# Each 2 MB load of an expert matrix issued as two transfers of 1 MB

## The edit

A helper `in_halves` issues the columns 0 to h and h to the end of a destination as two transfers on the same queue. Each adds 16 to the slot's semaphore, and TensorE's counts are doubled accordingly: it still waits for a matrix as a whole. The pieces of the special loads that count on the slot's semaphore are halved as well (1 MB into two of 512 KB).

```diff
+            def in_halves(dst, w, signal):
+
+                h = dst.shape[1] // 2
+                sp.dma_start(dst[:, 0:h], w[:, 0:h]).then_inc(signal, 16)
+                sp.dma_start(dst[:, h:], w[:, h:]).then_inc(signal, 16)
+
             def moe_load(u, expert):
 
                 part, _ = MOE_UNITS[u]
                 w = t_in["w_" + part][0, expert].rearrange("e (p k) c -> p (e k c)", p=P)
-                sp.dma_start(slot(PRE_UNITS + u), w).then_inc(S(f"moe_in{u % RING}"), 16)
+                in_halves(slot(PRE_UNITS + u), w, S(f"moe_in{u % RING}"))
...
                 def arrive(part, q):
                     u = MOE_UNITS.index((part, q))
-                    pe.wait_ge(*at(f"moe_in{u % RING}", it * 32 + 16 * (u // RING + 1)))
+                    pe.wait_ge(*at(f"moe_in{u % RING}", it * 64 + 32 * (u // RING + 1)))
```

More of the change, by code:

```diff
@@ L538, in split_load @@
                 sp.wait_ge(*at("out_mm", TT + 2))
-                sp.dma_start(dst[:, h:], w[:, h:]).then_inc(S(f"moe_in{RING - 1}"), 16)
+                in_halves(dst[:, h:], w[:, h:], S(f"moe_in{RING - 1}"))
             def last_load(expert):
@@ L544, in last_load @@
                 dst, h = slot(PRE_UNITS + 2 * RING - 1).rearrange("p (k c) -> p k c", k=4), D // 2
-                sp.dma_start(dst[:, :, 0:h], w[:, :, 0:h]).then_inc(S(f"moe_in{RING - 1}"), 16)
+                in_halves(dst[:, :, 0:h], w[:, :, 0:h], S(f"moe_in{RING - 1}"))
                 sp.dma_start(dst[:, :, h:], w[:, :, h:]).then_inc(S("moe_half"), 16)
@@ L597, in _ @@
             sp.wait_ge(*at("moe_g", 1))
-            sp.dma_start(dst[:, h:], w[:, h:]).then_inc(S(f"moe_in{RING % RING}"), 16)
+            in_halves(dst[:, h:], w[:, h:], S(f"moe_in{RING % RING}"))
             with sp.Fori(0, NB - 1) as b:
```

## What the kernel has to compute

```python
def hier_moe(x, w_group, b_group, w_expert, b_expert, w_gate, w_up, w_down):
    ...                       # top-1 group of 8, then top-2 experts within it
    def run_block(args):
        xb, e = args
        h = jax.nn.silu(xb @ w_gate[e]) * (xb @ w_up[e])     # w_gate, w_up: (64, 1024, 512)
        return h @ w_down[e]                                 # w_down: (64, 512, 1024)
    ...                       # each token: the gated sum of its two experts
```

## The kernel as it stood

| what | before |
|---|---|
| median time of the runs | 1483.11 us |
| profiled execution: its own time, its span | 1482.48 us, 1480.7 us |
| busy: TensorE matmul, VectorE, ScalarE | 1235.6, 496.0, 293.6 us |
| chain that ended last: transfers, TensorE | 53%, 44% of the span |
| of that, chain steps through the gate loads | 46% of the span |
| TensorE idle ahead of the gate and up products (line 1230) | 176.0 us |
| TensorE idle ahead of the down products (line 1259) | 33.6 us |
| whole 2 MB expert loads (up, gate, down) | 64, 63, 62 |
| median from issue to landing of those | 26.8, 26.0, 27.1 us |

### Profiler output for the unedited kernel

The page is one execution under the profiler, slowest core; times in us unless marked ns, Lnnn a source line. Parts: engine busy times, 40 slices in busy tenths (PEclk is TensorE's granted clock), DMA queues, the critical chain, the costliest instruction groups (busy, mean ns, idle before and its releaser), DMA issues.

```text
span 1480.7 us, 34399 instructions
## 1 busy us (share of the span) xinstructions
PE 1235.6 (83%) x15164; PEld 947.1 (64%) x15164; DVE 496.0 (33%) x1038; ACT 293.6 (20%) x740; POOL 53.2 (4%) x89
## 2 busy tenths in 40 slices
PE   9999977677767777686777786877799999999998
PEld 6566756556556556565555565655678687888854
DVE  1663222122121120221221202212278555566644
ACT  3433221012021120210111202101232222211100
POOL 4101000000000000000000000000010110000000
PEclk9999999899899997998999989989999999999999
DMA  9539999999999999999999999999993351555420
GB/s 343 193 140 380 381 428 428 428 428 428 428 429 428 429 428 429 428 429 428 429 428 428 428 428 429 428 428 428 408 336 114 128 184 59 171 171 170 171 85 29
DMA packets 79759, 493.01 MB, mean 333 GB/s; under 512 B 4924, under 2 KB 28696, under 8 KB 55144
## 3 DMA queue, kind: packets, MB, share of 16 engines
q1 hardware_dynamic: 77792, 486.69, 80.1%
q0 software_dynamic: 1520, 4.91, 1.1%
q10 hardware_dynamic: 408, 0.86, 0.2%
HBM read 491.39 MB, written 1.05 MB: 333 GB/s over the span
## 4 chain that ended last, share of the span: by engine, by line
DMA 53%; PE 44%; DVE 1%; issue 1%; ACT 0%; POOL 0%; SPq 0%; DVEq 0%; POOLq 0%
DMA ring<-in_w_gate_dram 46%; PE bank L1678 8%; PE bank L1230 6%; DMA ring<-in_w_down_dram 5%; PE bank L881 4%; PE bank L1725 4%; PE bank L1358 4%; PE bank L1043 2%; DMA ring<-in_w_up_dram 2%; PE bank L1544 1%; PE bank L805 1%; PE bank L1654 1%; PE bank L1407 1%; PE bank L781 1%; PE bank L1587 1%; PE bank L1624 1%
## 5 line engine op out<-in xcount | busy, mean ns | idle before, releaser
L1230 PE MATMUL bank<-ring,big 128*32 128x128 f32 x8192 | 302.6, 309 | 176.0 <-DMA ring<-in_w_gate_dram 117.6
L1230 PEld LDWEIGHTS bank<-ring,big 128*32 128x32 f32 x8192 | 261.3, 125 | 226.8 <-DMA ring<-in_w_gate_dram 89.0
L2592 DVE TENSOR_TENSOR big<-big,bank 128x128 f32<-128x128 f32 x64 | 24.1, 376 | 498.5 <-PE bank L1230 498.5
L1259 PE MATMUL bank<-ring,big 128*32 128x256 f32 x1536 | 101.0, 406 | 33.6 <-DMA ring<-in_w_down_dram 33.1
L1982 ACT ACTIVATE big<-bank 32x256 f32<-32x256 f32 x96 | 35.9, 374 | 388.9 <-PE bank L1259 387.7
L2604 DVE COPY big<-bank 32x256 f32<-32x256 f32 x96 | 40.5, 422 | 195.7 <-PE bank L1259 194.2
L1259 PEld LDWEIGHTS bank<-ring,big 128*32 128x32 f32 x1536 | 50.3, 114 | 65.0 <-issue 28.3
L1245 PEld LDWEIGHTS bank<-aux,c 128*128 128x128 f32 x512 | 65.5, 200 | 15.0 <-issue 15.0
L1245 PE MATMUL bank<-aux,c 128*128 x512 | 74.3, 290 | 0.0
L881 PE MATMUL bank<-ring,xT 128*128 128x512 f32 (+1 forms) x160 | 67.9, 563 | 0.2 <-DVE xT L2231 0.2
L1205 PE MATMUL bank<-big,xn 128*128 128x128 f32 x512 | 65.1, 288 | 0.0
(11 more groups left out here) (482 smaller groups left out, 1691.3 us busy)
## 6 DMA issues: line engine op xcount, KB each, us to landing
ring<-in_w_up_dram SPq DMA_DIRECT2D x64, 2048.0 KB, 26.8
ring<-in_w_gate_dram SPq DMA_DIRECT2D x63, 2048.0 KB, 26.0
ring<-in_w_down_dram SPq DMA_DIRECT2D x62, 2048.0 KB, 27.1
ring<-in_w_gate_up_dram SPq DMA_DIRECT2D x22, 1024.0 KB, 7.7
ring<-in_w_down_dram SPq DMA_DIRECT2D x14, 1024.0 KB, 6.9
ring<-in_w_in_dram SPq DMA_DIRECT2D x12, 1024.0 KB, 14.8
ring<-in_w_in_dram SPq DMA_DIRECT2D x3, 2048.0 KB, 25.1
ring<-in_w_out_dram SPq DMA_DIRECT2D x2, 2048.0 KB, 18.5
```

What stands on the lines that cost most here:

```text
L1230: i = pe.matmul(dst[TOK * j:TOK * (j + 1), 0:P], xg[:, k, TOK * q:TOK * (q + 1)], w[:, k, j * P:(j + 1) * P], start=(k == 0), stop=(k == K ...
L1259: i = pe.matmul(bank[6 + q % 2][TOK * m:TOK * (m + 1), 0:SEQ], hT[:, q % 2, TOK * k:TOK * (k + 1)], w[:, k, SEQ * m:SEQ * (m + 1)], start= ...
```

## Forecast, written ahead of the run

Transfers were taken to pace the experts' loop, so any load cost is added to the end: 0.07 us for packets plus something for ends, 0.085 us per load, 16 us in all, giving 1499 us, range 1487 to 1522.

## Timing with the edit

Slower: a run takes 0.95% more time than it did.

The changed kernel takes 1497.24 us, the median of 4 runs (1496.5 to 1497.88), beside 1482.97 us for the kernel before (4 runs, 1481.95 to 1483.47). The ratio is 1.0095, with a 95% interval of 1.0083 to 1.0107: 14.3 us slower.

A forecast was written before the change was run, and what follows sets the result against it.

The forecast's parts named there:

- The bound from smaller packets: Second block's first loads, 2 KB packets at about 387 GB/s: 2 MB take 5.42 us instead of 4.90, 0.52 us more.
- this reading: In the experts' loop, added packets carry all the cost: 9.3 ns each, 0.07 us per load, 14 us over 189 loads.
- the other one: In the experts' loop, the end of a transfer carries all the cost: 0.52 us per load, 98 us.
- a small share of time: Time that full-size packets leave unused in the loop, taken as speaking for packets carrying the cost; no size given.
- something for the ends: Allowance for transfer ends in the loop beside the packets' 0.07 us, making 0.085 us per load, 16 us.
- The way to the other side: In the loop, the slowdown of 2 KB packets vanishes well below 8 KB: 428 GB/s, 1483 us within 0.2%; same, 0.13.
- Nothing gained: In the loop, TensorE waits for both halves, slots free no earlier, and a five-load queue hides issuing twice: no gain.

## Review

### Why the prediction was right

- **What bounds the kernel.** The prediction held that the transfers pace the experts' loop, so that whatever a load costs the DMA engines comes out at the end. The loop took 13.1 of the 14.6 us that the profiled span gained, with the DMA engines busy throughout in both kernels, and the part behind the loop took 415.0 us before and 414.9 us after.
- **The main cause: twice as many data packets, at about 9.5 ns each per DMA engine.** A partition's row of 16 KB went as one packet and now goes as two of 8 KB, which is 8 more packets per engine and load. Between 300 and 900 us the rate fell from 428.5 to 421.9 GB/s (257.11 and 253.16 MB), so 2 MB take 0.076 us longer; over 189 whole loads that is 14.4 us, and 14.3 us were measured. Packets of 8 KB with the load left as a single transfer, on 159 of the loads, took 11.6 us more than the kernel before (1495.21 against 1483.63 us). With packets of 4 KB, again in one transfer, the kernel took 35.6 us more (1519.19 us): three times the added packets, three times the loss.
- **The bound from smaller packets.** The price was not seen on 8 KB packets beforehand; it was drawn from the second block's loads in 2 KB packets at about 387 GB/s, as 0.52 us per 2 MB, or 9.3 ns if packets carry it all. The runs put it at 9.5 ns for both 8 and 4 KB. The forecast chose this reading over the other one, that the end of a transfer carries the cost, because full-size packets leave a small share of time unused. The rows that it names don't show such a share (the engines read 1.01 busy), so the choice was right but thinly backed; the runs bear it out. The Trainium skill, "DMA: Bandwidth & Descriptors", section "Why small descriptors are slow (HBM only)", names a fixed cost of about 3 cycles per packet inside the DMA engine. The traces agree that there is a fixed cost per packet, but not on its size. If these are cycles of the 850 MHz that the Trainium skill, "DMA: Bandwidth & Descriptors", section "Where 436 GB/s comes from", gives for the fabric, 3 of them are 3.5 ns, an estimate; 9.5 ns were measured.
- **What was too cautious.** The rest of the bound, up to 98 us, was for the case that the end of a transfer carries the cost, and beside the packets' 0.07 us per load the forecast left "something for the ends": 0.085 us per load, 16 us. As far as the runs can tell, that term should have been zero. With each load as four transfers of 512 KB the kernel took 1518.59 us, with the same 4 KB packets in one transfer 1519.19 us: 477 more ends on each engine, and no loss. Without the term the sum gives the 14 us that were measured, and the range could have ended well below 1522 us. The Trainium skill, "DMA: Bandwidth & Descriptors", section "Anatomy of one DMA — SWDGE (gpsimd) path", calls the semaphore write itself "essentially free", of transfers that GpSimd issues; these two times, of transfers that SyncE issues into a full queue, agree.
- **The way to the other side.** The strongest doubt was that what slows 2 KB packets might vanish well below 8 KB, so that the time stays at 1483 us. It did not come true: each added packet of 8 KB costs 9.5 ns, as one of 4 KB does.
- **Nothing gained.** The prediction held that nothing is won back, since TensorE waits for both halves, and that issuing twice is hidden behind a queue of five loads. Both held for the time. But the issues themselves got longer, up to 4.25 us in place of 0.33 us (last section), which the prediction did not foresee.
- **The chances.** Slower was given 0.83. The time is 0.95% longer, clear of its interval. With a limit of 2% for slower, neither that nor the forecast of 1499 us (1.1%) would count, so the chance fits only a finer limit, such as the 0.2% within which the prediction's other side kept the time.

The traces' records of single packets put the cost into the packets' own time: 614.7 ns on average for 16 KB and 313.7 ns for 8 KB, so two of 8 KB last 12.7 ns longer than one of 16 KB, a little of which overlaps with the neighbours. Not settled is where in the path of a transfer it arises, in the engine or at the memory. Packets larger than 16 KB were not tried.

### What to carry to other kernels

Where a full DMA queue sets the pace, count packets, not transfers: cutting a row in two costs the DMA engine that carries it one more packet's price (here 9.5 ns), while cutting a load into more transfers with the same packets cost nothing. Cut a load only where a consumer can start on the first piece, and then so that rows stay whole where the consumer allows it; no run here tried that. Before splitting, look for a stretch of the same trace with smaller packets and a full queue: its rate prices the change.

### What the runs showed that was not expected

The issue of a transfer can itself take microseconds once many packets are queued, and then the chain of waits names the issuing engine. SyncE's own timeline at 500 us of the kernel before (start, duration, line):

```profile
501.17 0.33 SPq L530 DMA_DIRECT2D ring<-in_w_gate_dram  x1
504.35 0.33 SPq L530 DMA_DIRECT2D ring<-in_w_up_dram  x1
```

and after the change:

```profile
500.30 0.33 SPq L529 DMA_DIRECT2D ring<-in_w_down_dram  x1
500.73 3.77 SPq L530 DMA_DIRECT2D ring<-in_w_down_dram  x1
```

The second half's issue took 3.77 us. It is not the number of transfers alone that does this. With four pieces of 4 KB in one transfer per load, no more transfers are queued than before, and the issues are as long; with two pieces of 8 KB in one transfer they stay short:

```profile
498.48 4.85 SPq L534 DMA_DIRECT2D ring<-in_w_down_dram  x1
```

```profile
501.46 0.54 SPq L534 DMA_DIRECT2D ring<-in_w_down_dram  x1
```

Over the whole kernel, every issue of a whole load took 0.33 to 0.35 us before; the changed kernel's second pieces took up to 4.25 us, four pieces in one transfer up to 9.95 us, and two pieces in one transfer at most 0.67 us. With four transfers per load the page's chain by engine and line blames SyncE's issuing (SPq) for most of the span:

```profile
SPq 55%; PE 37%; issue 5%; DMA 1%; DVE 1%; ACT 0%; POOL 0%; DVEq 0%; POOLq 0%
SPq L536 53%; PE bank L1687 8%; PE bank L889 4%; PE bank L1734 4%; PE bank L1367 4%; SPq L532 2%; PE bank L1051 2%; PE bank L1553 1%; DMA ring<-in_w_gate_dram 1%; PE bank L1239 1%; PE bank L813 1%; PE bank L1663 1%; PE bank L1416 1%; PE bank L789 1%; PE bank L1596 1%
```

With the same packets in one transfer per load the chain has this share far lower:

```profile
PE 44%; DMA 37%; SPq 15%; DVE 1%; issue 1%; ACT 0%; POOL 0%; DVEq 0%; POOLq 0%
```

Yet the two kernels take the same time, 1518.59 and 1519.19 us, at the same 413 GB/s. So the issuing seems to wait there for a queue that is already full, and the 53% to be transfer time under another name; that is inferred from the equal times, and how much the queue holds was not measured.

The other point is what is left when the packets' price is taken off: 4.894 us per 2 MB less 8 x 9.5 ns is 4.82 us, which is 435 GB/s for 16 engines, an estimate from the rates above. The Trainium skill, "DMA: Bandwidth & Descriptors", section "Where 436 GB/s comes from", gives 435.2 GB/s as the ceiling of the ports. No run here moves data without packets, so none shows it directly, but the records of single packets agree: a packet of 8 KB is 614.7 - 313.7 = 301.0 ns shorter than one of 16 KB, and 8192 bytes in 301.0 ns are 27.2 GB/s per engine, 435 GB/s for 16.
